# The small products of two steps put together ahead of every second weight unit, in the two hybrid layers

## What was changed

PE's loop over the steps of a hybrid layer no longer does the small products of step s ahead of the unit of step s. At an even s it does none. At an odd s it does those of step s - 1 (heads, jobs, compression) and then those of step s, ahead of the unit of step s. The loops of SP, ACT and DVE stay as they are, and no product is added or left out.

```diff
         for s in range(O0 + KT):
             self.enter.enter_pe(pe, s)
-            self.pe_heads(pe, s)
-            self.pe_jobs(pe, s)
-            self.pe_compress(pe, s)
+            for part in ((s - 1, s) if s % 2 else ()):
+                self.pe_heads(pe, part)
+                self.pe_jobs(pe, part)
+                self.pe_compress(pe, part)
             if s < O0:
                 self.pe_project(pe, s)
```

## The program it belongs to

```
h = rms_norm_2(x, pre_g)
p = split_columns(h @ w_in + b_in)
o_sb = stick_breaking_attention(heads(p["sb_q"]), heads(p["sb_k"]), heads(p["sb_v"]))
o_nsa = native_sparse_attention(heads(p["nsa_q"]), ...)
o_fox = forgetting_attention(heads(p["fox_q"]), heads(p["fox_k"]), heads(p["fox_v"]), log_f)
o_mla = latent_attention(p["mla_cq"], p["mla_ckv"], p["mla_k_rope"], ...)
mix = jnp.concatenate([o_sb * silu(gate), o_nsa * silu(gate), o_fox * ..., o_mla * ...], axis=-1)
return x + rms_norm_2(mix @ w_out, post_g)
```

## The kernel as it stood

| | before |
|---|---|
| median of 3 runs | 3283.09 us (3281.07 to 3284.25) |
| the profiled execution | 3282.84 us, of which the span from first to last instruction is 3280.7 us |
| PE busy | 3248.3 us, 99% of the span |
| PE weight loads (PEld) | 2833.0 us, 86% |
| DVE busy | 2021.0 us, 62% |
| ACT busy | 1630.6 us, 50% |
| mean granted TensorE clock | 0.999 of full |
| first hybrid layer, steps 9 to 68 | about 2380 to 2724 us of the span |
| second hybrid layer, steps 9 to 68 | about 2853 to 3193 us |

### Profiler output for the unedited kernel

How to read it: one execution, slowest core, us unless ns; L and a number is a source line. 1 busy time by engine, 2 the same in 40 slices (tenths; PEclk the granted TensorE clock), 3 DMA queues, 4 the chain that set the end, 5 groups by cost and what they waited for, 6 DMA issues and landing times.

```text
span 3280.7 us, 43057 instructions
## 1 busy us (share of the span) xinstructions
PE 3248.3 (99%) x18198; PEld 2833.0 (86%) x18198; DVE 2021.0 (62%) x2458; ACT 1630.6 (50%) x1885; POOL 0.2 (0%) x4
## 2 busy tenths in 40 slices
PE   9999999999999999999999999999999999999998
PEld 7778888888888999998888888888898888898987
DVE  6765674675665555555567477566655665674654
ACT  5555553553454444443555355345555654564653
POOL 0000000000000000000000000000000000000000
PEclk9999999999999999999999999999999999999999
DMA  7525556556566555555555555555674466764554
GB/s 237 175 91 181 191 199 212 189 184 221 189 202 202 186 181 179 186 186 173 182 186 191 192 192 189 195 192 197 220 222 152 125 194 226 251 187 138 162 167 180
DMA packets 499240, 615.53 MB, mean 188 GB/s; under 512 B 21781, under 2 KB 383407, under 8 KB 498024
## 3 DMA queue, kind: packets, MB, share of 16 engines
q1 hardware_dynamic: 495464, 606.45, 56.6%
q10 hardware_dynamic: 3584, 6.33, 0.6%
HBM read 606.39 MB, written 12.63 MB: 189 GB/s over the span
## 4 chain that ended last, share of the span: by engine, by line
PE 97%; DVE 1%; DMA 1%; ACT 1%; issue 0%; SPq 0%; DVEq 0%; ACTq 0%
PE bank L275 33%; PE bank L285 17%; PE bank L264 14%; PE bank L266 14%; PE bank L265 14%; PE bank L2499 1%; PE bank L2544 1%; PE bank L2482 1%; PE bank L501 1%; DMA raw<-in_w_in 0%; PE bank L2466 0%; PE bank L1442 0%; PE bank L1431 0%; PE bank L2484 0%; DVE low L247 0%
## 5 line engine op out<-in xcount | busy, mean ns | idle before, releaser
L247 DVE TENSOR_TENSOR low<-raw,high 128x2048 fp32r<-128x2048 f32 (+3 forms) x563 | 1240.4, 2204 | 858.2 <-ACT high L239 853.7
L239 ACT ACTIVATE high<-raw 128x2048 fp32r<-128x2048 f32 (+3 forms) x563 | 1039.5, 1847 | 1214.1 <-PE bank L285 602.1
L275 PE MATMUL bank<-h,high 128*128 128x512 f32 x4672 | 1125.0, 393 | 0.0
L275 PEld LDWEIGHTS bank<-h,high 128*128 128x128 f32 x4672 | 860.8, 188 | 171.7 <-issue 2.4
L285 PEld LDWEIGHTS bank<-h,low 128*128 128x128 f32 x4672 | 599.0, 191 | 22.7
L285 PE MATMUL bank<-h,low 128*128 128x256 f32 x4672 | 606.0, 283 | 0.0
L264 PE MATMUL bank<-high,y_high 128*128 128x512 f32 x1208 | 472.3, 391 | 0.0
L266 PE MATMUL bank<-high,y_low 128*128 128x512 f32 x1208 | 470.4, 389 | 0.0
L265 PE MATMUL bank<-low,y_high 128*128 128x512 f32 x1208 | 470.2, 389 | 0.0
L264 PE MATMUL bank<-high,h 128*128 128x256 f32 (+4 forms) x1112 | 361.8, 325 | 4.1 <-DVE low L247 2.8
L266 PE MATMUL bank<-high,h 128*128 128x256 f32 (+4 forms) x1112 | 354.2, 318 | 0.0
(11 more groups left out here) (300 smaller groups left out, 1831.4 us busy)
## 6 DMA issues: line engine op xcount, KB each, us to landing
raw<-in_w_up SPq DMA_DIRECT2D x176, 1024.0 KB, 5.0
raw<-in_w_down SPq DMA_DIRECT2D x88, 1024.0 KB, 5.1
raw<-in_w_in SPq DMA_DIRECT2D x84, 1024.0 KB, 5.2
raw<-in_b_w_qkv SPq DMA_DIRECT2D x72, 1024.0 KB, 5.0
raw<-in_w_out SPq DMA_DIRECT2D x32, 1024.0 KB, 5.0
raw<-in_b_w_o SPq DMA_DIRECT2D x24, 1024.0 KB, 5.0
raw<-in_a_w_qkv SPq DMA_DIRECT2D x23, 1024.0 KB, 5.1
raw<-in_a_w_o SPq DMA_DIRECT2D x16, 1024.0 KB, 5.1
```

The costliest lines, as they stand in the source:

```text
L239: act.activation(c.high[u % SPLIT][:, 0:n], c.raw[u % RAW][:, 0:n], ACT.Copy).then_inc(c.w_high, 1)
L247: dve.tensor_tensor(c.low[u % RAW][:, 0:n], c.raw[u % RAW][:, 0:n], c.high[u % SPLIT][:, 0:n].bitcast(F32), ALU.subtract).then_inc(c.w_low, 1)
L275: pe.matmul(banks[:, i, :], wh[:, k, i * P:(i + 1) * P], c.h[:, k0 + k, :, :].rearrange("p a n -> p (a n)"), start=k0 + k == 0, stop=False ...
```

## Timing with the edit

New time over old: 1.0131, so slower.

The changed kernel takes 3327.4 us (3323.1 to 3330.5, four runs) against 3283.3 us (3281.1 to 3284.3, four runs) for the kernel before: ratio 1.0131, 95% interval [1.0119, 1.0144]. It is 1.3% slower; forecast were 3320 us, range 3303 to 3338.

A forecast was written before the change was run, and what follows sets the result against it. PE was taken to bound the kernel. Open round trips +38.4 us, waits that go -0.8, restarts -5 and clock +5 gave +37.6 on 3282.8, so 3320 us, 1.1% slower; range 3303 to 3338.

The forecast's parts named there:

- What bounds: Whole kernel: PE, busy for 99% of the span, alone sets the time, so any wait on PE is paid in full.
- Jobs, with ACT's order behind them: Hybrid job pairs: PE waits for takes, and for copies behind ACT's take and gate; 13.35 us a layer, the largest term.
- The row on the table load: ACT at step 28: the 1.28 us load begins 0.02 us after the take, so no extra 1.38 us drain was counted.
- Scores behind scores: Pairs with scores in both steps: PE waits for DVE's round trip on the first scores; 4.4 us a layer.
- turn behind turn: Pairs turning weights in both steps, chiefly 40/41 and 66/67: PE waits for ACT's copy; 1.45 us a layer.
- The waits that go: Stick-breaking steps 46 to 52: PE comes later, giving back two 0.4 us waits for turned weights; -0.8 us.
- What is late next: DVE's `low` for step s + 2 comes later, but 2.5 us of slack in narrow sparse pairs covers it; costed at nothing.
- the rival in which splitting becomes the bound: Ten narrow pairs a layer: DVE hands `low` over about 1 us late; 10 to 20 us more, 3330 to 3340; chance 0.12.
- Restarts that go: About 22 pairs a layer lose one weight-stream restart on PE; taken as -5 us, bounds -8.8 and nothing.
- The clock: Long PE waits in the hybrid layers bring falls to half clock; three falls, +5 us, bounds 0 and +10.
- The rival in which the clock falls everywhere: Waits of 1 to 2.4 us also bring clock falls, ten or so; 3332 us, chance 0.12.
- The signs of being wrong: PE's waits for L2703 under 2 us, waits for `low` at even-step units, or half clock behind the pairs each time.

The follow-up runs named there:

- Copy first: The changed kernel, with ACT copying a step's turned weights ahead of the job's take and the gate; 3304.8 us, ratio 1.0062 to the kernel before.
- the seven pairs: The kernel before, with only the pairs starting at steps 14, 16, 42, 46, 48, 50 and 62 joined; 3284.3 us against 3283.7, ratio 1.0001.
- only 28 and 30: The kernel before, with only the pairs 28/29 and 30/31 joined; 3306.2 us against 3285.4, ratio 1.0065.
- keep busy: The changed kernel, with 14 unread products on PE ahead of the heads of steps 29 and 31; 3320.6 us, ratio 1.0109 to the kernel before.
- all but 28 and 30: The changed kernel, with the pairs 28/29 and 30/31 not joined; 3311.6 us, ratio 1.0082 to the kernel before.
- all but 26, 28 and 30: The changed kernel, with the pairs 26/27, 28/29 and 30/31 not joined; 3304.2 us, ratio 1.0061 to the kernel before.

## Review

### Why the prediction was right, and where its terms were not

**How these terms are measured.** For a pair of steps e and e + 1 take the time from the start of the unit of step e - 1 to the start of the unit of step e + 1. Both kernels do the same products in it, so the difference is what the pair costs. For 40/41 in the first layer, the changed kernel and then the kernel before:

```profile
2587.59 4.03 PE L275 MATMUL bank<-h,high 128*128 128x512 f32 x16
...
2601.88 4.03 PE L275 MATMUL bank<-h,high 128*128 128x512 f32 x16
```

```profile
2564.72 4.00 PE L275 MATMUL bank<-h,high 128*128 128x512 f32 x16
...
2578.49 4.01 PE L275 MATMUL bank<-h,high 128*128 128x512 f32 x16
```

That is 14.29 against 13.77 us, so this pair costs 0.52, though the list of waits shows none there. I call this "from unit to unit".

**What bounds.** Right: PE was busy for 98% of the changed kernel's span (99% before), and every open round trip came out of the end time, with DVE and ACT no busier.

**Jobs, with ACT's order behind them.** Right, place and size. 28/29 was predicted at 3.75 and measured at 3.86; 30/31 3.7 and 3.8, 38/39 2.4 and 2.2, 32/33 1.65 and 1.55, 34/35 1.05 and 0.95, 12/13 0.8 and 0.85. These are the idle times of the trace plus 0.25; from unit to unit 38/39 is 2.1, 32/33 1.6 and 34/35 0.9. Copy first shows the cause at 28, 30 and 38, and the two kernels with only and without 28 and 30 the weight. The row on the table load held again: it begins at 2492.05, 0.01 us after the take's end at 2492.04, and the gate follows at 2493.35, 0.02 us after the load. With the 1.38 us of drain that the Trainium skill gives in "ScalarE: Activation LUTs", section "What ACT_TABLE_LOAD costs", this wait would have been some 5.1 us (3.75 + 1.38, an estimate); the trace does not agree.

**Scores behind scores, turn behind turn.** Nearly right. Predicted 4.4 + 1.45 = 5.85 for a layer; measured from unit to unit 0.7, 0.5, 0.05, 0.6, 0.5, 0.5 and 0.75 for the seven score pairs, together 3.7, and 0.5 and 0.9 for the turns, 5.1 in all. At 22/23, where I had 0.4, there is no wait at all. The 26 waits of the list are 29.2 us idle, with 0.25 for each another 6.5: 35.7. From unit to unit, with the two at 40/41 that the list lacks, all of them are 36.3 against the predicted 38.4.

**The waits that go.** Right: the two of the earlier trace rows are gone, -0.9 from unit to unit where I had -0.8.

**What is late next.** I cost it at nothing. Two cases were not. `low` of step 12 in the second layer is late by 1.0 us, and that of step 11 in the first by 3.4 instead of 2.8. With the longer fall at step 11, steps 10 to 13 cost 2.6 us more than the wait at job 13. How much of it the change made is not shown: where neither 10 nor 12 is joined, these steps cost 1.5 us more than before in the first layer (the seven pairs) or 2.3 in the second (only 28 and 30), and undoing the two pairs shortened the wait of step 12 by 0.6 us. And DVE, held at the scores of step 26, is late with `hy_stage` for the job of 28. That cost shows only where 28 is not joined, so the sum was not wrong by it, but my account of single pairs was: their costs are not independent. Of the rival in which splitting becomes the bound came this one wait at step 12, a unit 262 columns wide, and nothing in the other narrow pairs.

**Restarts that go.** This term was mis-sized: -5 predicted, 0 measured (-0.2 from unit to unit over all pairs that hold no wait). The prediction named the bound that came true, the joined groups paying as much among themselves, and then took a value in the middle. The earlier trace rows compares a unit behind small products with one behind a unit, and that does not show what two small groups pay when they meet.

**The clock.** The other mis-sized term: +5 predicted, 7 by the medians and 9.8 by the profiled execution measured. All four waits of 3.6 us brought a fall, not three, and a fall lasted 6.83 us three times out of four instead of 3.42. The rival in which the clock falls everywhere (3332) didn't come: waits under 3.6 us brought no fall in the changed kernel but the one at step 11; it was the four falls that were longer. The waits at 38/39 (1.95 us idle) brought none in the changed kernel, as the prediction had it, but one of two did in keep busy. The rule that it cited from the Trainium skill, in "TensorE: Matmul & The Clock Gate", section "HAM oscillation — how this bites in real kernels", that a gap is paid again in the clock, held for the four waits of 3.6 us; keep busy shows it by taking the gap away and leaving the wait.

**The signs of being wrong.** It named three. PE's waits for L2703 under 2 us: not so at 28 and 30, with 3.6 us. PE waiting for `low` at units of even steps: this did come once, 0.96 us at step 12 of the second layer. Units at half clock behind the pairs each time: so behind 28 and 30 in both layers, and behind no other pair but that of step 11, where the kernel before has it too. Of the other things that it said of the profile, the 5.57 us for the second of two L275 units in a row came to the hundredth (2593.36 to 2598.93 in the changed kernel); PE's idle time went up by 30.5 us where it said some 38, since the trace reads each wait too short and the waits are 2 us less.

**The sum.** Predicted +37.6. Measured in the profiled execution +47.7. From unit to unit over both layers: scores 7.3, turns 2.9, the waits at 28 and 30 15.2 (what these pairs cost in keep busy), 32 and 34 5.0, 38 4.2, job 13 1.7, together 36.3; waits gone -0.9; steps 10 to 13 otherwise +2.6; clock behind 28 and 30 +9.8; restarts -0.2; in all 47.6. Against the prediction that is -2.1 for the waits, -0.1 for those that go, +2.6 for what was cost at nothing, +4.8 for the restarts and +4.8 for the clock: 10 us in all. The median is only 44.1 above that of before, so 6.5 off: the profiled execution was the slowest of the four, with a granted clock of 0.995, where the fastest had 0.997. The mechanism was right and the range wide enough to hold the two mis-sized terms.

**What stays open.** Why a fall lasts 3.42 us in one case and 6.83 in the next is not shown by any of these kernels. The spread of the changed kernel's runs, 7.4 us, is wider than the 1.6 to 2.3 of keep busy and copy first; that it comes from falls of different length is likely, since the clock of the runs goes with their time, but only the profiled execution shows its falls. The short waits were not separated from one another by a kernel, only from unit to unit in the traces. How late the loads of steps 10 to 13 come differs from kernel to kernel and has no cause shown.

### What to carry to other kernels

Where several engines take turns on small products, one large product between two such groups is what hides the round trip: before joining groups, take the consumer's whole in-order list between its input and its answer, for that, not the one instruction that answers, is the wait. Count what a cover hides for every engine, since a group that comes one unit later makes its consumer late for everything behind it, and the next job may pay (26 for 28, and 16 for 18). A saving from fewer interruptions should be measured where the groups meet, not taken from a stretch without any.

### What the runs showed of the hardware

- Behind PE's idle stretches of 2.8 to 3.6 us in the hybrid layers the granted clock fell to 0.50 in every profiled execution, for 3.41 to 3.42 or for 6.83 us and never for another time: 1.7 to 3.1 us more for the work in it. In three kernels a stretch of 1.79 or 1.95 us brought a fall of 3.41 us too, in one of the two layers only (all but 28 and 30, keep busy, all but 26, 28 and 30), and in the changed kernel two stretches of 1.95 brought none.
- An idle time of PE in the trace is 0.15 to 0.3 us shorter than the wait, since it begins at the modelled end of the product before: 3.62 for the 3.86 us between PE's last issue and its next start, 1.31 for the 1.62 that the pair of 32 costs from unit to unit, 1.95 for the 2.11 of 38.
- Two small groups of float32 products that meet pay about as much between them as each pays for the restart of the weight stream: 0.09 against 0.10 us at 42/43.
